# A two-layer encoder trunk: four weight units per arriving tile, residual and power matrices on VectorE, a fourth pair of gate banks

## The chip, the cores and the metric

The kernel runs on one core of a Trainium2 chip. The metric is the device time of one execution in microseconds (us). A profile of one execution gives when each engine worked, and on what. The engines are PE (TensorE, the matrix multiplier), DVE (VectorE), ACT (ScalarE), POOL (GpSimd) and SP (SyncE, which here only issues DMAs). "PEld" is PE's weight load, which overlaps its matmuls.

## The reference, cut to what matters

The input is x, 512 positions of 1024 features, in float32. There are two layers. Each layer has three stages, each of them a sandwich of norms around a block, added to the residual h:

```python
h = h + 0.5 * rms_norm(swiglu(rms_norm(h, g[0]), gate1, up1, down1), g[1])   # D_FF = 2816
h = h +       rms_norm(mixer (rms_norm(h, g[2])), g[3])
h = h + 0.5 * rms_norm(swiglu(rms_norm(h, g[4]), gate2, up2, down2), g[5])
swiglu(x) = (silu(x @ w_gate) * (x @ w_up)) @ w_down
```

The mixer projects 1024 features to 1796 columns. From these come a sliding-window attention with rotary positions (8 query heads, q, k, v named qa, ka, va), a complex diagonal state-space layer (16 groups of 16 channels, 64 states each, input columns us, called SSM below), and a forgetting attention (4 heads, qc, kc, vc, fc). Their outputs are normed and multiplied by w_out. The state-space layer needs matrices of powers of its eigenvalues; they depend on parameters alone, and the kernel works them out during the first feed-forward stage of the layer ("set-up").

## The kernel before, in words

The activations are kept transposed: a tile is 128 features by 512 positions, and hT holds the residual as 8 such tiles. A **unit** is a weight block of 1024 rows by 128 columns (8 blocks of 128 by 128; the down projection has units of 1408 rows). To keep float32 accuracy each weight is split into a high part and a low part, and so is each activation tile; a product takes three matmuls (high by high, high by low, low by high). A unit of 8 blocks is thus 24 matmuls of 128x512, all into one PSUM bank.

The way of a unit n: SP loads it into one of 4 raw slots (it waits until the unit that was there is split); ACT copies it to the high part (`split`, L842, after the unit that used this slot for split weights is multiplied); DVE subtracts to get the low part (`low`, L1273, which raises the semaphore w_split); PE multiplies it (`unit_x`, L469 to L471, after w_split). There are two slots for split weights (wh, wl) and one extra (whx, wlx, on the memory of the tiles sig and full). Each engine runs its instructions in the order written; the order of the splits among the other work of ACT and DVE is written out by hand.

A feed-forward stage has 44 gate and up units (22 pairs, one pair for each of 22 tiles of the inside), then 16 down units. For each pair f DVE and ACT together work out silu(gate) * up: `silu` is a chain that goes to and fro between DVE (L1341, L1345, L1348, L1350) and ACT (three functions at L917 to L921, one at L923), then `times_up` (L1355) frees the pair of banks (gu_free), ACT writes the high part of the result (`high`, L927) and DVE the low part (`low_h`, L1362). Three pairs of banks are used at the start of a stage and two after it. One `low` stands behind the silu of each of the tiles 0 to 2; from then on (`four`) a tile has two, one ahead of silu and one behind it.

At the end of a stage `post_norm` works through the 8 tiles: DVE multiplies the output tile by the norm (L1331), POOL adds it to the residual (`residual`, L1846; the first tile is added by DVE, L1334), ACT makes the high part of the next stage's input (`pre_norm`, L871), DVE the low part (`x_low`, L1288). As the tiles come, PE multiplies each with two units (`first_two`, L491 to L496): 6 matmuls per tile. Units 2 and on follow as whole units. The next norm's sum of squares (`pre_sum`, L504 on PE) is multiplied midway in unit 3; its root (L855, L857) is what silu of tile 0 waits for.

The set-up runs on POOL (`ssm_setup`): small operations first, then 6 of 128x1024 for the input matrix bbd, then the tables rotc and dec, then 6 of 128x1024 for the output matrix cad, all through `times` (L1724 to L1732). PE and ACT have six set-up steps (`ssm_matrix`, transposes and 64 small matmuls; copies on ACT) behind the units named in STEP_UNIT; step 5 (the 64 matmuls, L537) waits for the copy of step 4, which stands in ACT's order three units behind the unit of step 4.

In the mixer nine column tiles are projected ahead, the SSM's input matmuls (`ssm_in`, L644) follow the seventh of them, DVE turns and scans their result (L1509, L1519), POOL multiplies it by rotc (L1868 on), and `ssm_out` (L655, L660: 96 small matmuls) waits for that, ahead of attention step 2 of 32. In attention step 30 and 31 ACT and DVE split the first two units of the output projection, whose two banks (OUT) are freed tile by tile (y_used, L1313, L1316). Around the change these lines set the order:

```python
for d in range(KD + 2):                       # post_norm on DVE, before
    if d < KD: V.tensor_tensor(y(d), y(d), rstd, ALU.mult)
    if d == 0: V.tensor_tensor(hT[:, 0, :], hT[:, 0, :], y(0), ALU.add)
    if d >= 2 and more: x_low(s + 1, d - 2)
for f in range(3):                            # start of a gate/up stage on DVE, before
    silu(fn, gu_pair(f), ...)
    low_unit(n0 + 5 + f, gu_slot(5 + f, f_ffn))
    times_up(fn, f % 2, gu_pair(f), n0 + 2 * f + 1)
```

Of the kernel before, what the change touches and what calls it, by code (L numbers as in the profile page):

```python
# [7 lines left out]
F32 = mybir.dt.float32  # L8
# [33 lines left out]
STEP_UNIT = {12: 1, 13: 2, 14: 3, 15: 4, 18: 5}  # L42
SET_J = 6
# [15 lines left out]
EXTRA = 2  # L59
# [5 lines left out]
        ("kc0", KC0), ("vc0", VC0), ("qc0", QC0), ("kc1", KC0 + P), ("vc1", VC0 + P), ("qc1", QC0 + P)]  # L65
TILE = {name: m for m, (name, _) in enumerate(COLS)}
N_COLS = len(COLS)
N_AHEAD = TILE["kc0"]
IN_BANK0 = (0, 4, 6, 8)
IN_BANK1 = (1, 5, 7) + tuple(range(N_AHEAD, N_COLS))  # L70
# [13 lines left out]
def bank_of(m):  # L84

    return (0, IN_BANK0.index(m)) if m in IN_BANK0 else (1, IN_BANK1.index(m)) if m in IN_BANK1 else (m, None)


def gu_slot(u, q):

    return q if u == 0 else EXTRA if u == 1 else (u + 1 + q) % 2


def in_slot(u):

    return (1, EXTRA, 0, EXTRA)[u] if u < 4 else (u + 1) % 2


def down_slot(i, q):

    return (i + 1 + q) % 2


def out_slot(i):

    return (i + 1) % 2


def first_slot(pi, i):

    return in_slot(i) if pi == 1 else gu_slot(i, pi // 2)


def gu_pair(f):

    return f if f < 3 else (f + 1) % 2
# [36 lines left out]
def build(nc, x, norm_gains, ffn1_gate, ffn1_up, ffn1_down, w_in, swa_sinks, lam_re, lam_im, log_dt,  # L153
# [8 lines left out]
    with ExitStack() as ctx:  # L162
# [43 lines left out]
        with ExitStack() as setup:  # L206
# [16 lines left out]
            zeros = at("zeros", [P, SEQ])  # L223
            dskT = at("dskT", [P, GROUPS])
            dtmp = at("dtmp", [P, GROUPS, 16])
        qa = sb("qa", [P, SWA_PAIRS, SEQ])
# [19 lines left out]
        sb("tmat_rest", [P, 2, SEQ])  # L246
        rot = sb("rot", [P, 4, SEQ])
# [10 lines left out]
        PROJ, S_BANK, PT_BANK, PV_BANK, Y_BANK = (0, 1, 2, 3), (2, 3), 4, 0, (5, 7)  # L258
        SET_BANK = (6, 7)
# [50 lines left out]
        z_bbd = sem("ssm_input_powers_ready")  # L310
# [58 lines left out]
        def w_high(slot, k0, k1):  # L369
            return whx[:, k0:k1, :] if slot == EXTRA else wh[:, slot, k0:k1, :]  # L370

        def w_low(slot, k0, k1):
            return wlx[:, k0:k1, :] if slot == EXTRA else wl[:, slot, k0:k1, :]

        def w_tile(t, slot, k):
            return (whx if t is wh else wlx)[:, k, :] if slot == EXTRA else t[:, slot, k, :]


# [71 lines left out]
        def _(pe):  # L450
# [16 lines left out]
            def three(bank, slot, kw, kx, first, last):  # L467

                pe.matmul(bank, w_tile(wh, slot, kw), xh[:, kx, :], start=first, stop=False)  # L469
                pe.matmul(bank, w_tile(wh, slot, kw), xl[:, kx, :], start=False, stop=False)  # L470
                return pe.matmul(bank, w_tile(wl, slot, kw), xh[:, kx, :], start=False, stop=last)  # L471
# [10 lines left out]
            def first_two(n, banks, xn, ks, slots):  # L482

                for k in ks:
# [4 lines left out]
                    for i in range(2):  # L489
                        bank = ps[banks[i]][:, :]  # L490
                        pe.matmul(bank, w_tile(wh, slots[i], k), xh[:, k, :], start=(k == 0), stop=False)  # L491
                        pe.matmul(bank, w_tile(wl, slots[i], k), xh[:, k, :], start=False, stop=False)

                    pe.wait_ge(x_rdy, xn * KD + k + 1)
                    for i in range(2):
                        mm = pe.matmul(ps[banks[i]][:, :], w_tile(wh, slots[i], k), xl[:, k, :], start=False,  # L496
                                       stop=(k == KD - 1))
                        if k == KD - 1:
                            mm.then_inc(unit_done, 1)

# [14 lines left out]
            def ssm_matrix(l, step):  # L515
# [9 lines left out]
                elif step <= 4:  # L525
                    pe.wait_ge(z_bbd, l + 1)
# [17 lines left out]
            def ffn(l, base_gu, base_down, f_ffn, d_base):  # L544
# [5 lines left out]
                first_two(n0, (0, 1), l * 4 + STAGE_X[pi], range(KD), [gu_slot(i, f_ffn) for i in range(2)])  # L550
                for u in range(2, 8):
                    f = u // 2
                    if u == 6:

                        pe.wait_ge(gu_free, tiles + 3)
                    unit_x(n0 + u, gu_slot(u, f_ffn), ps[2 * gu_pair(f) + u % 2][:, :],
                           midway=pre_norm(l * 3 + pi) if u == 3 else None)
                    if u == 4 and f_ffn == 0:
                        ssm_matrix(l, 0)

                def four(j, step_of):
                    for i in range(4):
                        if i % 2 == 0:

                            pe.wait_ge(gu_free, j * 2 + (tiles + i // 2 + 1))
                        unit_x(j * 4 + (n0 + i), gu_slot(4 + i, f_ffn), ps[2 * gu_pair(4 + i // 2) + i % 2][:, :])
                        if i in step_of:
                            ssm_matrix(l, step_of[i])

                if f_ffn == 0:  # L570
                    for j in range(2, SET_J):
                        four(j, {u - 4 * j: step for u, step in STEP_UNIT.items()})
                with pe.Fori(2 if f_ffn else SET_J, KF // 2) as j:
                    four(j, {})

                def down_pair(j, peeled):
                    for i in range(4):
# [9 lines left out]
                        slot = down_slot(i, f_ffn)  # L587
# [12 lines left out]
            def mixer(l):  # L600
# [8 lines left out]
                def project(m, midway=None):  # L609
# [3 lines left out]
                    for h in range(nu):  # L613
                        unit_x(base + u0 + h, in_slot(u0 + h), ps[PROJ[b]][:, :], h * (KD // nu), KD // nu, midway)

                def project_half(m, half):
# [6 lines left out]
                    for k in range(half * (KD // 2), (half + 1) * (KD // 2)):  # L623
                        mm = three(ps[PROJ[b]][:, :], in_slot(u), k, k, k == 0, k == KD - 1)
# [12 lines left out]
                def ssm_in():  # L637

                    pe.wait_ge(mat_ld, (l + 1) * 48)
                    pe.wait_ge(u_ld, (l + 1) * (16 * CL))  # L640
                    for t in range(ST):
# [117 lines left out]
                first_two(base, PROJ, l * 4 + STAGE_X[1], range(KD), [in_slot(i) for i in range(2)])  # L759
                for m in range(2, N_AHEAD):  # L760
# [1169 lines left out]
```

## Time and profile before

| what | value |
|---|---|
| time, median of 3 runs | 2119.14 us (2118.96 to 2119.75) |
| time of the profiled execution | 2122.53 us, its span 2120.7 us |
| PE | 1986.1 us busy, 94% of the span, 8966 matmuls |
| DVE | 1128.5 us busy, 53% |
| ACT | 881.7 us busy, 42% |
| POOL | 328.8 us busy, 16% |
| mean granted clock of PE | 0.961 of full speed |
| DMA | 188.43 MB, mean 89 GB/s |

An engine's busy time says how long instructions ran on it, not that it ran without holes: matmuls overlap, and a busy PE at half clock does half the work. The view of windows gives the same for a stretch, with the clock; the view of waits says what ended the idle time of an engine.

### The profile page before, as it was taken

The page shows a single profiled execution, that of the slowest core. Times are in us where ns is not written, and L with a number is a line of the kernel's source. Part 1 is how long each engine was busy: PE and PEld are TensorE (multiplying, and loading weights), DVE is VectorE, ACT ScalarE, POOL GpSimd, SP SyncE. Part 2 cuts the span into 40 slices and gives each one's busy share as a digit, 9 for nine tenths or more (in the row PEclk, how much of TensorE's full clock was granted, in tenths as well). Part 3 has the DMA queues.
Part 4 walks back from the last instruction along what each step waited for, and adds up shares of the span by engine and source line. Part 5 has one row for each costly group of instructions (what it writes and reads, how often), then busy time and mean ns, then how long its engine had stood idle before and what let it go on. Part 6 is the DMA issues. An engine that isn't in the chain of part 4 may idle for free.

```text
span 2120.7 us, 25155 instructions
## 1 busy us (share of the span) xinstructions
PE 1986.1 (94%) x8966; PEld 1583.2 (75%) x8966; DVE 1128.5 (53%) x1523; ACT 881.7 (42%) x1398; POOL 328.8 (16%) x475
## 2 busy tenths in 40 slices
PE   5889999988998999999989999998899889999996
PEld 4678888767666788888767788886776667888885
DVE  4665553285655655552376555425745476555423
ACT  4444442253653544442244444323545445444321
POOL 5831000033000100000088300002220020000002
PEclk9999999998999999999999899999979999999998
DMA  5233343251203233333323433333411122333321
GB/s 163 70 116 100 94 115 95 58 182 41 51 20 90 60 99 99 93 111 96 88 76 89 117 103 101 104 91 124 110 26 35 50 74 85 99 99 100 106 82 40
DMA packets 330419, 188.43 MB, mean 89 GB/s; under 512 B 6980, under 2 KB 325416, under 8 KB 329320
## 3 DMA queue, kind: packets, MB, share of 16 engines
q1 hardware_dynamic: 324520, 168.65, 27.6%
q0 software_dynamic: 5824, 18.79, 3.2%
q8 instruction: 45, 0.74, 0.2%
q14 instruction: 30, 0.25, 0.0%
HBM read 175.72 MB, written 11.67 MB: 88 GB/s over the span
## 4 chain that ended last, share of the span: by engine, by line
PE 75%; DVE 12%; ACT 8%; issue 3%; POOL 1%; DMA 0%; SPq 0%; POOLq 0%; DVEq 0%; ACTq 0%
PE ps L469 15%; PE ps L471 15%; PE ps L470 15%; PE ps L592 7%; PE ps L591 7%; PE ps L590 7%; DVE wl L1273 2%; DVE yF L1331 1%; ACT wh L842 1%; DVE xl L1288 1%; PE ps L730 1%; DVE yM L1331 1%; DVE sig L1345 1%; DVE sig L1350 1%; DVE sig L1348 1%
## 5 line engine op out<-in xcount | busy, mean ns | idle before, releaser
L469 PE MATMUL ps<-xh,wh 128*128 128x512 f32 x1640 | 655.1, 399 | 34.3 <-DVE wl L1273 27.6
L1273 DVE TENSOR_TENSOR wl<-raw,wh 128x1024 fp32r<-128x1024 f32 (+2 forms) x280 | 377.3, 1349 | 552.1 <-ACT wh L842 550.8
L471 PE MATMUL ps<-xh,wl 128*128 128x512 f32 x1640 | 646.9, 394 | 0.0
L470 PE MATMUL ps<-xl,wh 128*128 128x512 f32 x1640 | 646.9, 394 | 0.0
L842 ACT ACTIVATE wh<-raw 128x1024 fp32r<-128x1024 f32 (+2 forms) x280 | 314.5, 1125 | 464.4 <-PE ps L592 334.7
L469 PEld LDWEIGHTS ps<-xh,wh 128*128 128x128 f32 x1640 | 313.1, 191 | 109.0 <-DVE wl L1273 26.6
L471 PEld LDWEIGHTS ps<-xh,wl 128*128 128x128 f32 x1640 | 312.6, 191 | 66.7
L470 PEld LDWEIGHTS ps<-xl,wh 128*128 128x128 f32 x1640 | 312.8, 191 | 65.4 <-issue 1.4
L592 PE MATMUL ps<-Hh,wl 128*128 128x512 f32 x704 | 277.7, 394 | 0.0
L591 PE MATMUL ps<-Hl,wh 128*128 128x512 f32 x704 | 275.9, 392 | 0.0
L590 PE MATMUL ps<-Hh,wh 128*128 128x512 f32 x704 | 274.2, 390 | 0.4
L1846 POOL TENSOR_TENSOR hT<-hT,yF 128x512 f32<-128x512 f32 x28 | 44.8, 1614 | 741.7 <-DVE yF L1331 741.7
L590 PEld LDWEIGHTS ps<-Hh,wh 128*128 128x128 f32 x704 | 132.2, 188 | 31.1 <-DVE wl L1273 2.1
L591 PEld LDWEIGHTS ps<-Hl,wh 128*128 128x128 f32 x704 | 132.2, 188 | 30.6
L592 PEld LDWEIGHTS ps<-Hh,wl 128*128 128x128 f32 x704 | 132.6, 188 | 26.6
L927 ACT ACTIVATE Hh<-full 128x512 f32 (+1 forms) x88 | 55.6, 632 | 221.7 <-DVE full L1355 221.7
L1345 DVE SCALAR_TENSOR_TENSOR sig<-sig 128x512 f32<-128x512 f32 x88 | 65.8, 748 | 130.8 <-ACT sig L921 130.8
L917 ACT ACTIVATE sig<-sig 128x512 f32<-128x512 f32 x88 | 55.7, 632 | 152.6 <-DVE sig L1341 152.6
L1348 DVE TENSOR_TENSOR sig<-sig 128x512 f32<-128x512 f32 x88 | 65.9, 749 | 61.4 <-ACT sig L923 61.4
L923 ACT ACTIVATE sig<-sig 128x512 f32<-128x512 f32 x88 | 55.6, 632 | 71.7 <-DVE sig L1345 71.7
L1851 POOL DMA_DIRECT2D vmat<-ssm_v x2 | 1.1, 560 | 482.8 <-DVEq L1307 482.8
L1350 DVE TENSOR_TENSOR sig<-sig,rstd 128x512 f32<-128x512 f32 x88 | 66.7, 758 | 3.0
(280 smaller groups left out, 2073.2 us busy)
## 6 DMA issues: line engine op xcount, KB each, us to landing
raw<-in_ffn_gate SPq DMA_DIRECT2D x88, 512.0 KB, 3.9
raw<-in_ffn_up SPq DMA_DIRECT2D x88, 512.0 KB, 3.8
raw<-in_ffn_down SPq DMA_DIRECT2D x64, 704.0 KB, 4.6
raw<-in_w_in SPq DMA_DIRECT2D x28, 512.0 KB, 4.1
raw<-in_w_out SPq DMA_DIRECT2D x16, 512.0 KB, 3.6
yF<-in_x SPq DMA_DIRECT2D x1, 2048.0 KB, 9.8
ssm_t<-zeros POOLq DMA_DIRECT2D x8, 256.0 KB, 5.4
ssm_c<-cad POOLq DMA_DIRECT2D x2, 1024.0 KB, 4.9
```

Of the source, the lines that this page charges most:

```text
L469: pe.matmul(bank, w_tile(wh, slot, kw), xh[:, kx, :], start=first, stop=False)
L470: pe.matmul(bank, w_tile(wh, slot, kw), xl[:, kx, :], start=False, stop=False)
L471: return pe.matmul(bank, w_tile(wl, slot, kw), xh[:, kx, :], start=False, stop=last)
L590: pe.matmul(bank, wh[:, slot, k, :], Hh[:, f, :], start=(f == 0), stop=False)
L591: pe.matmul(bank, wh[:, slot, k, :], Hl[:, f, :], start=False, stop=False)
L592: mm = pe.matmul(bank, wl[:, slot, k, :], Hh[:, f, :], start=False, stop=(f == KF - 1))
L842: act.activation(w_high(slot, 0, nk), raw[:, slot4, 0:nk, :], ACT.Copy).then_inc(w_hi, 1)
L917: act.activation(e, g, ACT.Abs).then_inc(si_a, 1)
L1273: V.tensor_tensor(w_low(slot, 0, nk), raw[:, slot4, 0:nk, :], w_high(slot, 0, nk).bitcast(F32), ALU.subtract).then_inc(w_split, 1)
L1345: V.scalar_tensor_tensor(e, g, 0.0, e, ALU.min, ALU.subtract).then_inc(si_v, 1)
L1348: V.tensor_tensor(e, g, e, ALU.mult).then_inc(si_v, 1)
L1350: V.tensor_tensor(e, e, rstd[:, :], ALU.mult).then_inc(si_v, 1)
```

## The change: what it does

- Nothing is removed from the mathematics; the matmuls stay the same in number and shape.
- The residual additions move from POOL to DVE (`post_norm`); POOL's `residual` is gone.
- `first_two` at the start of the stages becomes `first_four`: units 0 to 3 (in the mixer us0, us1, fc, ka) are multiplied with each arriving tile, in the order of FIRST. (The output projection keeps `first_two`.) The norm's sum moves from midway in unit 3 to midway in unit 4. Slots for split weights are added on the memory of qa (whq) and of rot (whr).
- The start of a gate/up stage has four tiles ahead of the loop: a low behind silu of tiles 0 and 1, and ahead of silu of tiles 2 and 3; pairs 2 and 3 of banks are used once each.
- The 12 operations of 128x1024 move from POOL's `times` to DVE, one behind each of the units 10 to 21 (`powers_step`). The set-up steps stand behind other units; POOL's own set-up in layer 1 waits for the pre-norm's root.
- In the mixer vc0 and kc0 change places, low 6 moves ahead, `ssm_in` and what follows come one unit later, `ssm_out` at attention step 4 instead of 2, the GELU steps two later. `ssm_in` waits also for the rotated qa0.
- The third unit of the output projection is split together with the first two.

```diff
-STEP_UNIT = {12: 1, 13: 2, 14: 3, 15: 4, 18: 5}
-SET_J = 6
+STEP_UNIT = {12: 0, 15: 1, 16: 2, 17: 3, 18: 4, 20: 5}
+POWER_AT = 10
+SET_J = 7
+FIRST = (((0,), (0, 1, 2)), ((1,), (0, 1, 2)), ((0, 1), (3,)), ((2,), (0, 1, 2, 3)), ((3,), (0, 1, 2, 3)),
+         ((4,), (0, 1, 2, 3)), ((5,), (0, 1, 2, 3)), ((6, 7), (0,)), ((6, 7), (1,)), ((6, 7), (2,)), ((6, 7), (3,)))
...
+def gu_slot(u):
+    return (0, X_SIG, 1, X_QA)[u] if u < 4 else u % 2
+def in_slot(u):
+    return (0, X_SIG, X_QA, X_QA, 1)[u] if u < 5 else (u + 1) % 2
+def out_slot(i):
+    return (1, 0, X_ROT)[i] if i < 3 else i % 2
+def gu_pair(f):
+    return f if f < 4 else f % 2
...
+            def first_four(cols, xn):
+                seen = set()
+                for ks, us_ in FIRST:
+                    for u in us_:
+                        if u not in seen:
+                            seen.add(u)
+                            pe.wait_ge(w_split, cols[u][0] + RAW_SLOTS + 1)
+                    for k in ks:
+                        pe.wait_ge(x_hi, xn * KD + k + 1)
+                        for u in us_:
+                            bank = ps[u][:, :]
+                            pe.matmul(bank, w_tile(True, cols[u][1], k), xh[:, k, :], start=(k == 0), stop=False)
+                            pe.matmul(bank, w_tile(False, cols[u][1], k), xh[:, k, :], start=False, stop=False)
+                        pe.wait_ge(x_rdy, xn * KD + k + 1)
+                        for u in us_:
+                            mm = pe.matmul(ps[u][:, :], w_tile(True, cols[u][1], k), xl[:, k, :], start=False, stop=(k == KD - 1))
+                            if k == KD - 1:
+                                mm.then_inc(unit_done, cols[u][2])
...
+                first_four([(n0 + i, gu_slot(i), 1) for i in range(4)], l * 4 + STAGE_X[pi])
+                for u in range(4, 8):
+                    if u == 6:
+                        pe.wait_ge(pre_r, l * 3 + pi + 1)
+                    unit_x(n0 + u, gu_slot(u), ps[2 * gu_pair(u // 2) + u % 2][:, :],
+                           midway=pre_norm(l * 3 + pi) if u == 4 else None)
...
             def post_norm(s):                                  # ACT
...
                 root(ps[POST_BANK][:, :], D_MODEL, rstd[:, :], ln_rdy, s * 2 + 2, post_r)
+                if s + 1 < 3 * DEPTH:
+                    split_ahead(s + 1, fourth(s + 1))
...
+                for f in range(4):                             # ACT, start of a gate/up stage
+                    if f >= 2:
+                        split_unit(n0 + 6 + f, gu_slot(6 + f))
+                    sigmoid(tiles + f)
+                    if f < 2:
+                        split_unit(n0 + 6 + f, gu_slot(6 + f))
+                    if f == 0:
+                        act.wait_ge(unit_done, n0 + 3 + SPLIT_SLOTS + 1)
+                    high(tiles + f, f % 2, bass.ds(f, 1))
...
-                for d in range(KD + 2):                        # DVE, post_norm
+                for d in range(KD + 1):
                     if d < KD:
                         V.tensor_tensor(y(d), y(d), rstd[:, :], ALU.mult).then_inc(yn, 1)
-                    if d == 0:
-                        dve.wait_ge(yn, s * KD + 1)
-                        V.tensor_tensor(hT[:, 0, :], hT[:, 0, :], y(0), ALU.add).then_inc(h_new, 1)
-                    if d >= 2 and more:
-                        x_low(s + 1, d - 2)
+                        dve.wait_ge(yn, s * KD + d + 1)
+                        V.tensor_tensor(hT[:, d, :], hT[:, d, :], y(d), ALU.add).then_inc(h_new, 1)
+                    if d >= 1 and more:
+                        x_low(s + 1, d - 1)
+                    if d == 1 and more:
+                        low_ahead(s + 1, fourth(s + 1))
...
-                for f in range(3):                             # DVE, start of a gate/up stage
+                for f in range(4):
                     fn = tiles + f
                     dve.wait_ge(unit_done, n0 + 2 * f + SPLIT_SLOTS + 1)
+                    if f >= 2:
+                        low_unit(n0 + 6 + f, gu_slot(6 + f))
                     silu(fn, gu_pair(f), ...)
-                    low_unit(n0 + 5 + f, gu_slot(5 + f, f_ffn))
+                    if f < 2:
+                        low_unit(n0 + 6 + f, gu_slot(6 + f))
                     times_up(fn, f % 2, gu_pair(f), n0 + 2 * f + 1)
+                def powers_step(k):
+                    ch, pw, o = (bbar, pw_b, bbd) if k < 6 else (cT, pw_c, cad)
+                    c_r, c_i = (ch[:, ri, :, :].unsqueeze(2).to_broadcast([P, ST, CL, 16]) for ri in range(2))
+                    p_r, p_i = (pw[:, ri, :, :].unsqueeze(3).to_broadcast([P, ST, CL, 16]) for ri in range(2))
...
+                        if set_up and 0 <= 4 * j + i - POWER_AT < 12:
+                            powers_step(4 * j + i - POWER_AT)
...
-SSM_IN_AHEAD, TURN_AHEAD, SSM_OUT_AT = 6, 9, 2
+SSM_IN_AHEAD, TURN_AHEAD, SSM_OUT_AT = 7, 10, 4
```

## Rows read from the trace of the kernel before

**Rows 1.** Waits of PE: what it waited for, us in total, times, longest.

```profile
PE ps L469 <- DVE wl L1273: 27.6, 11, 5.9
PE ps L491 <- ACT xh L871: 17.9, 3, 10.1
```

**Rows 2.** Windows: stretch, length, busy us (count) per engine, PE clock, DMA.

```profile
28.13:299.46 271.33, 256.89 (x1143) 210.35 (x1144) 160.51 (x185) 124.33 (x175) 91.34 (x162) 0.96 0.35 103
683.03:934.42 251.39, 246.98 (x1058) 200.67 (x1059) 153.27 (x190) 122.86 (x167) 11.26 (x7) 0.98 0.31 90
1061.42:1336.67 275.25, 262.30 (x1143) 212.96 (x1143) 168.39 (x190) 126.54 (x177) 109.72 (x182) 0.95 0.34 98
683.03:700.52 17.49, 15.12 (x48) 10.17 (x49) 16.89 (x15) 6.11 (x9) 11.26 (x7) 0.85 0.04 12
426.61:487.90 61.29, 57.90 (x287) 44.34 (x288) 50.88 (x60) 30.82 (x45) 18.17 (x17) 0.95 0.53 156
500.57:517.30 16.73, 16.73 (x97) 14.86 (x97) 0.00 (x0) 0.00 (x0) 0.00 (x0) 0.50 0.00 1
```

**Rows 3.** Timeline, stage boundary: start us, us, engine, operation, tiles, count, [idle before].

```profile
681.48 0.69 DVE L1334 TENSOR_TENSOR hT<-hT,yM 128x512 f32<-128x512 f32 x1
684.99 1.76 DVE L1331 TENSOR_TENSOR yM<-yM,rstd 128x512 f32<-128x512 f32 x1
686.67 0.74 DVE L1288 SCALAR_TENSOR_TENSOR xl<-hT,prm,xh 128x512 fp32r<-128x512 f32 x1
...
686.93 1.62 POOL L1846 TENSOR_TENSOR hT<-hT,yM 128x512 f32<-128x512 f32 x1 [0.73 <-DVE yM L1331]
```

**Rows 4.** Timeline of PE in units 5 and 6 of that stage.

```profile
720.18 0.39 PE L469 MATMUL ps<-xh,wh 128*128 128x512 f32 x1
720.86 0.39 PE L469 MATMUL ps<-xh,wh 128*128 128x512 f32 x1
725.60 0.50 PE L469 MATMUL ps<-xh,wh 128*128 128x512 f32 x1 [1.85 <-DVE wl L1273]
```

**Rows 5.** Timeline of DVE: silu of tile 0, start of tile 1, then the low of unit 10.

```profile
711.19 0.69 DVE L1341 TENSOR_TENSOR sig<-ps,rstd 128x512 f32<-128x512 f32 x1 [2.65 <-ACT rstd L857]
716.73 1.22 DVE L1273 TENSOR_TENSOR wl<-raw,wh 128x1024 fp32r<-128x1024 f32 x1
717.87 0.68 DVE L1355 TENSOR_TENSOR full<-ps,sig 128x512 f32<-128x512 f32 x1
718.70 0.69 DVE L1341 TENSOR_TENSOR sig<-ps,rstd 128x512 f32<-128x512 f32 x1
...
745.45 1.22 DVE L1273 TENSOR_TENSOR wl<-raw,wh 128x1024 fp32r<-128x1024 f32 x1 [1.76 <-ACT wh L842]
```

**Rows 6.** Timeline: DVE's low and POOL's power step in layer 0's set-up.

```profile
58.89 2.37 POOL L1727 TENSOR_TENSOR bbd<-bbar,pw_b 128x1024 f32<-128x1024 f32 x1
...
61.73 3.35 DVE L1273 TENSOR_TENSOR wl<-raw,wh 128x1024 fp32r<-128x1024 f32 x1
```

**Rows 7.** Groups of DVE by line: shapes, count, busy us, mean ns, idle before.

```profile
L1519 DVE TENSOR_TENSOR_SCAN gst<-dec,rot 128x512 f32<-128x512 f32 x4 | 4.7, 1210 | 0.0
L1457 DVE TENSOR_TENSOR us<-ps,rstd 128x512 f32<-128x512 f32 x4 | 4.4, 1097 | 8.8 <-ACT rstd L857 8.5
```

**Rows 8.** Timeline of DVE in the mixer; at L1499 the operand ones is broadcast.

```profile
466.80 1.23 DVE L1273 TENSOR_TENSOR wl<-raw,wh 128x1024 fp32r<-128x1024 f32 x1
...
470.02 1.22 DVE L1499 TENSOR_TENSOR_SCAN full<-ones,full 32x512 f32<-32x512 f32 x1
...
488.44 2.33 DVE L1519 TENSOR_TENSOR_SCAN gst<-dec,rot 128x512 f32<-128x512 f32 x2
```

**Rows 9.** Timeline: PE at the third unit of the output projection.

```profile
642.90 0.50 PE L469 MATMUL ps<-xh,wh 128*128 128x512 f32 x1 [3.23 <-DVE acc L1316]
```

**Rows 10.** Timeline, the last residual.

```profile
2099.11 9.65 DVE L1331 TENSOR_TENSOR yF<-yF,rstd 128x512 f32<-128x512 f32 x7
2100.07 11.03 POOL L1846 TENSOR_TENSOR hT<-hT,yF 128x512 f32<-128x512 f32 x7 [363.50 <-DVE yF L1331]
```

More of the change, by code:

```diff
@@ L467, in three @@
             def three(bank, slot, kw, kx, first, last):
-                pe.matmul(bank, w_tile(wh, slot, kw), xh[:, kx, :], start=first, stop=False)
-                pe.matmul(bank, w_tile(wh, slot, kw), xl[:, kx, :], start=False, stop=False)
-                return pe.matmul(bank, w_tile(wl, slot, kw), xh[:, kx, :], start=False, stop=last)
+                pe.matmul(bank, w_tile(True, slot, kw), xh[:, kx, :], start=first, stop=False)
+                pe.matmul(bank, w_tile(True, slot, kw), xl[:, kx, :], start=False, stop=False)
+                return pe.matmul(bank, w_tile(False, slot, kw), xh[:, kx, :], start=False, stop=last)
             def unit_x(n, slot, bank, k0=0, nk=KD, midway=None):
@@ L949, in four @@
                         else:
+                            if i == 3 and free is not None:
+                                act.wait_ge(z_done, free)
                             high(f + tiles, 1 - i // 2, bass.ds(f, 1))
@@ L952, in four, with steps @@
                             ssm_matrix(l, step_of[i])
+                def steps(j):
+                    return {u + 3 - 4 * j: step for u, step in STEP_UNIT.items()} if f_ffn == 0 else {}
+                four(2, steps(2), 2)
                 if f_ffn == 0:
-                    for j in range(2, SET_J):
-                        four(j, {u + 3 - 4 * j: step for u, step in STEP_UNIT.items()})
-                    act.wait_ge(z_done, l + 1)
-                with act.Fori(2 if f_ffn else SET_J, KF // 2) as j:
+                    for j in range(3, SET_J):
+                        four(j, steps(j), 0, l + 1 if j == SET_J - 1 else None)
+                with act.Fori(3 if f_ffn else SET_J, KF // 2) as j:
                     four(j, {})
@@ L1382, in four @@
+                def four(j, i0=0, set_up=False):
+                    for i in range(i0, 4):
                         n = j * 4 + (n0 + i)
-                        low(n, i, gu_slot(4 + i, f_ffn), KD)
+                        low(n, i, gu_slot(4 + i), KD)
                         f = j * 2 + (i // 2 - 1)
                         fb = 1 - i // 2
-                        b = gu_pair(3 + i // 2)
+                        b = 1 - i // 2
                         if i % 2 == 0:
@@ L1680, in mixer @@
                 out_last(l, l * (3 * KD) + KD + 7, yM[:, 7, :], 7, 1.0, OUT[1], 3)
-            for i in range(3):
+            for i in range(4):
                 low_ahead(0, i)
@@ L1838, in _ @@
             pool.wait_ge(s_small, 32)
-            def residual(s, y):
-                for d in range(1, KD):
-                    await_(yn, s * KD + d + 1)
-                    if d == 1:
-                        await_(h_new, (s + 1) * KD + 1)
-                    G.tensor_tensor(hT[:, d, :], hT[:, d, :], y(d), ALU.add).then_inc(h_new, 1)
             for l in range(DEPTH):
```

303 lines of the change are left out of this document (148 added, 155 removed).

## The prediction, made before the changed kernel was run

> **What bounds the kernel now.** I read the stages first, by windows, because a mean over the span hides where PE is late. A unit is 24 matmuls, eight times the 0.68 us from one first matmul of a block to the next [rows 4], so 5.44 us; a gate/up stage has 44 of them, 239.4 us, and 0.5 for the norm's sum. The plain second stage lasts 251.4 [rows 2], so it loses 11.6. The first stages also hold some 5.4 us of set-up matmuls; they last 271.3 and 275.3 and lose 26 and 30 [rows 2]. From there to the next stage's start PE runs without holes. The waits then say who is late: PE waits 27.6 us in all for the low parts of weights and 17.9 for the first tiles of a stage [rows 1].
>
> At a boundary the reader is to see one pattern. DVE's multiplication takes 1.76 us and POOL's addition 1.62 beside it [rows 3]; a tile comes every 2.35, from one to the next of these. Two units use 6 x 0.227 = 1.36 us of PE per tile. The first 48 matmuls take 17.5 us instead of 10.9; of the 6.6 lost, 0.15 x 17.5 = 2.6 is the clock (1.2 instead of 2.4 GHz after the hole at the boundary), the rest waits for tiles [rows 2].
>
> After that the chain silu, low, times_up decides. Tile 0 starts at 711.2, tile 1 at 718.7 [rows 5]: 7.5 us with one low in it, and each such low feeds one unit of 5.44. Unit 6 therefore waits until 725.6 [rows 4].
>
> **The change part by part.** Times T+ count from a stage's first matmul (683.0 in the example). I take the hole ahead of T as unchanged: the first tile goes the same way, and the added splits fill ACT's idle time before it.
>
> *Tiles.* DVE now does mult, add and x_low, some 0.69 + 0.69 + 0.67 = 2.05 us per tile [rows 3] with POOL quiet. PE wants 12 x 0.227 = 2.72, so no tile is waited for. Units 0 to 3 end at T+24.4 (21.8 and 2.6 for the clock). Before, with 17.5 + 2 x 5.44, it was T+28.4. That is 4.0 gained per boundary at this point, if it is kept.
>
> *The four tiles ahead of the loop.* This is where I expect it to be given back. The norm's sum comes at T+27.1, midway in unit 4; before it came at 17.5 + 5.44 + 2.72 = 25.7 and silu at T+28.2 [rows 5], 2.5 later. So silu of tile 0 starts at T+29.6. Low 6 ends 5.54 + 1.22 later, T+36.4; low 7 at T+43.9; times_up of tile 1 at T+44.5. For tiles 2 and 3 the low stands ahead of silu, and its split waits for times_up and ACT's `high`: 1.76 us idle and 1.22 for the low itself [rows 5]. With silu and times_up (6.2) a tile is 9.1 us, still with one low. Low 8 ends at T+47.5, low 9 at 56.6, low 10 at 65.7, low 11 (behind silu again) at 72.4. Without holes PE would start unit 10 at T+24.4 + 0.5 + 6 x 5.44 = 57.5 and unit 11 at 62.9. It is thus 9.5 late at unit 11, and 2.6 and some 1.2 for a clock that falls again after such holes (as in the stage before) make 13.3 against 11.6. From unit 12 PE is the slower one. Plain second stages: 1.7 us slower each, +3.4.
>
> *First stages.* Now POOL does no 128x1024 operation. Beside one (2.37) a low took 3.35 instead of 1.22 [rows 6]; that cost goes, and these stretches were the difference of 14 and 18 us between first and second stages. But each of the units 10 to 21 gets a power step on DVE. The trace has none there, so I bound it. Nearest row for size and operands is a low, 1.22. Upper end: an operation of 128x512 that writes scattered takes 1.10 instead of 0.69 [rows 7], which makes 2.04 at 1024. The steps write in order and only read repeated operands, and a scan with a repeated operand takes 1.22, one without 1.21 [rows 7, 8]; I take 1.22. None can cost less than nothing, since something is added.
>
> [...]
>
> Is a step hidden? A pair of tiles' units takes PE 10.9. DVE's chain for it is 1.76 + 1.22 + 5.54 + 1.14 + 0.6 = 10.25; two steps of about 1.15 hide partly in the 1.76 and make about 11.45. No cover is left: each of some five pairs adds 0.6, and ACT's copies of set-up steps 0 and 2 add 1.1 and 0.6 in the chain. Low 21 comes at T+132. Step 5 of the set-up stands ahead of unit 21 and now waits for the copy of step 4, three units behind unit 18, so behind times_up of tile 9: T+134. Ideal is T+24.4 + 0.5 + 17 x 5.44 + 5 x 0.35 = 119. So 15 lost there, 2.6 before and some 2.5 for the clock around step 5: 20.1. In layer 0 the fourth split ahead starts PE 1.1 later, but within more of the recovered clock: 20.4. Against 26 and 30 the gain is 5.6 and 9.9.
>
> *Mixer.* Units end at T+24.4 here too, but the next norm's root is again at T+29.6. Behind it DVE has us, cosr, fc and the rotation of ka before low 7; before, that low started at T+40.2 [rows 8], with low 6 (1.2) in the way and the root at the same point. So low 7 is ready at T+39.8 and PE, which wants it at 35.8, waits 4 us and loses some 2 in clock. The ninth tile ends at T+59 to 61; before 61.3 [rows 2]. The scan started 0.5 us after that end (488.44 against 487.90) because it waited only for the eighth tile; now it waits for the ninth: 5.9 later. From scan to `ssm_out` it is 12.1 [rows 2, 8], perhaps 11 with DVE quiet. `ssm_out` would start at T+76 to 78, before T+74, with two attention steps more behind it, worth about 4.5. It runs at half clock, 16.7 us [rows 2], and what follows must recover. I take 0 for both mixers (bounds -3 and +3 each). The GELU steps, two later, feed a matmul at attention step 19, eight steps behind them; I cost them at nothing.
>
> *Output projection.* Unit 2 waits until 642.9, and for acc, not for its weights [rows 9]: the bank. With the split out of the way its release comes some 1.6 earlier. The third low stands in front of the last norms of the attention, +1.15. Together -0.45 per layer, -0.9.
>
> *Tail.* POOL's seven additions last 11.0, until 2111.1 [rows 10]. On DVE seven pairs of 1.36, from the second multiplication at 2099.1 [rows 10], end at 2108.6: -2.5.
>
> What is moved past queues: SP's loads keep their order and wait for the same lows; POOL's DMAs for the SSM matrices are freed from `residual` and were not waited for.
>
> **The sum.** +3.4 - 5.6 - 9.9 + 0 - 0.9 - 2.5 = -15.5. In the profiled execution 2122.5 becomes 2107.0; the median of the runs is 3.4 lower, so I put the difference on it: 2103.6 us.
>
> **The rivals.**
>
> 1. *DVE's chain doesn't bind.* Then only the clock is lost at a stage's start: second stages gain 11.6 - 4 = 7.6 each, first ones 19 and 23, mixers 3 each: -65 with the rest, 2054. For it: the tiles' cover is real (2.05 against 2.72). Against: the 7.5 and 9.1 us per low are sums of rows. Chance 0.07.
> 2. *`ssm_out` keeps the full clock.* It ran at 1.2 GHz for 16.7 us though PE had matmuls in all of it [rows 2]. If the stall ahead of it shrinks below what lets the clock fall, it takes half, 8.4 less per layer: 2087. Together with a somewhat shorter chain 2080 to 2095. Chance 0.14. The Trainium skill ("TensorE: Matmul & The Clock Gate", Part 1) has the clock return once PE is busy; the trace disagrees for this stretch, which is why I don't count it.
> 3. *Slower: the power steps cost 2.04 us or are stretched by POOL's tables.* They stand in a chain without slack, so each 0.82 more is PE's: 24 x 0.82 = 19.7, which gives 2123. It decides from 1.22 + 15.5 / 24 = 1.87 us per step. For it: a low took 3.35 beside POOL [rows 6], and in layer 1 POOL's tables start later. Against: POOL's operations there are small, and the reads are in order. With it, or with mixers at their bad end, above 2123.4: chance 0.12.
> 4. *The gains cancel* (mixers at +3, a longer stall at step 5): 2115 to 2123. Chance 0.12.
>
> **How the numbers follow.** My own case, 2095 to 2115, has 0.55. The range leaves out rival 1 and the lower half of rival 2, and the upper end of rival 3: 2084 to 2121. A measurement here tells 0.2% (4.2 us) from no change: faster 0.76, same 0.12, slower 0.12.
>
> **What would show it.** Right: at T+ the first 96 matmuls in 24.4 us without a wait for xl; PE waiting for wl at units 6, 7, 9, 10 and 11, the longest at 10 (3.6); power steps of 1.22; a hole of about 3 us ahead of L537's matmuls; second stages 253 us, first ones 265; a hole of 4 us at the mixer's eighth unit; `ssm_out` at clock 0.5. Wrong: second stages below 248, or power steps near 2, or a mixer front shorter by more than 3.

## The result and the profile after

The changed kernel takes 2146.5 us (median of 4 runs, 2141.0 to 2149.5), the kernel before beside it 2119.1: ratio 1.0127, 95% interval 1.011 to 1.0144. It is slower by 27 us where I had forecast 15.5 less. The profiled execution took 2141.0 us with a span of 2139.2, at the low end of its runs, so the table below accounts for 18.5 us of difference and not for all 27. A "hole" is a stretch between two stages in which PE has next to nothing to do.

From the start of each piece on PE in both traces, the changed kernel less the kernel before, in us:

| piece | layer 0 | layer 1 | forecast for both |
|---|---|---|---|
| first matmul of the kernel | +1.1 | | in the next row |
| first gate/up stage | -4.8 | -8.2 | -15.5 |
| **hole between down stage and mixer** | **+11.7** | **+12.1** | **0** |
| **mixer, first matmul to output projection** | **+5.8** | **+4.7** | **0** |
| output projection, to the next stage | -3.1 | -1.5 | -0.9 |
| second gate/up stage | +1.5 | +1.8 | +3.4 |
| tail | | -2.6 | -2.5 |

The two bold rows are 34.3 us, the distance between -15.5 and +18.5 but for 0.3; the other rows add up to -15.8. The windows of the changed kernel that answer to [rows 2]: layer 0's first stage, the hole, the mixer's front, the SSM output, layer 0's second stage, layer 1's first stage.

```profile
29.18:295.74 266.56, 256.37 (x1143) 209.45 (x1143) 158.13 (x196) 122.51 (x174) 55.35 (x143) 0.97 0.35 100
417.02:434.60 17.58, 1.98 (x6) 0.52 (x4) 4.83 (x8) 4.77 (x8) 3.42 (x4) 0.65 0.89 304
434.60:496.50 61.90, 58.14 (x287) 46.87 (x288) 46.01 (x62) 28.86 (x43) 5.23 (x9) 0.91 0.34 88
513.19:528.50 15.31, 15.31 (x98) 13.66 (x96) 3.10 (x8) 2.20 (x8) 0.00 (x0) 0.54 0.12 34
693.72:946.58 252.86, 245.81 (x1059) 201.46 (x1059) 150.85 (x197) 121.82 (x166) 0.00 (x0) 0.98 0.31 90
1073.62:1340.63 267.01, 255.96 (x1142) 208.56 (x1143) 167.55 (x209) 124.93 (x176) 67.57 (x156) 0.97 0.35 100
```

In the second line no engine is busy for even a third of the time, while the DMA share is 0.89 at 304 GB/s, which points to a transfer. The waits of PE, answering to [rows 1]:

```profile
PE ps L537 <- ACT xh L922: 43.0, 5, 16.0
PE ps L493 <- DVE wl L1317: 36.4, 21, 3.8
```

The first counts five starts of a stage. In the kernel before PE stood idle at the same five for 3.8 to 3.9 us each, 19.1 in all. But xh is only whom PE waited for; who held ACT stands one step further back, in the timeline of that hole (start us, us, engine):

```profile
419.62 17.23 SPq L425 DMA_DIRECT2D raw<-in_w_in  x5
...
422.54 0.69 DVE L1378 TENSOR_TENSOR hT<-hT,yF 128x512 f32<-128x512 f32 x1
432.78 1.06 ACT L891 ACTIVATE wh<-raw 128x1024 fp32r<-128x1024 f32 x1 [12.40 <-DMA raw<-in_w_in]
433.75 1.32 ACT L922 ACTIVATE xh<-hT,prm 128x512 fp32r<-128x512 f32 x2
...
434.60 0.77 PE L537 MATMUL ps<-xh,wh 128*128 128x512 f32 x1 [15.60 <-ACT xh L922]
```

The first two residual tiles are there at 423.2. ACT's next instruction is the split of the mixer's fourth weight unit, `ka` (unit 4 in SP's count, as `fc` comes in two halves), and it waits 12.4 us for its weights to land; `xh` is queued behind it. The DMA issues of 419 to 420 us say why it is late (KB each, us from issue to landing):

```profile
vmat<-ssm_v POOLq DMA_DIRECT2D x1, 1024.0 KB, 6.8
cmat<-ssm_c POOLq DMA_DIRECT2D x1, 1024.0 KB, 9.0
cosr<-const SPq DMA_DIRECT2D x1, 512.0 KB, 3.9
raw<-in_w_in SPq DMA_DIRECT2D x1, 512.0 KB, 13.1
gluw<-in_ssm_glu_w SPq DMA_DIRECT2D x1, 256.0 KB, 4.3
```

SP's program has `mixer_params` ahead of the load of unit 4. It waits for the down stage's last bank and then queues `cosr` and `gluw`, and from 419.3 to 420.9 us POOL issues 3 MB (`tmat`, also 1 MB, follows the two above). All this was so before the change. The kernel before made the same load at the same point, and it was as slow (timeline, then issues of 423 to 424 us):

```profile
423.32 9.48 SPq L401 DMA_DIRECT2D raw<-in_w_in  x3
```

```profile
raw<-in_w_in SPq DMA_DIRECT2D x1, 512.0 KB, 13.0
```

It landed about 10 us after PE had begun the mixer at 426.6, and nobody wanted it before. The change moved its reader ahead of the first tile and left the load where it was.

The Trainium skill ("DMA: Bandwidth & Descriptors", Specifications) gives 435 GB/s as the ceiling of the path into SBUF. The trace agrees, as its windows stay just under that:

```profile
421.00:424.00 3.00, 0.00 (x0) 0.00 (x0) 2.17 (x4) 0.00 (x0) 1.71 (x1) 0.72 1.02 392
424.00:427.00 3.00, 0.00 (x0) 0.00 (x0) 0.00 (x0) 0.00 (x0) 0.00 (x0) 0.50 1.02 418
427.00:430.00 3.00, 0.00 (x0) 0.00 (x0) 0.00 (x0) 0.00 (x0) 0.00 (x0) 0.50 1.04 423
```

### The profile page after: what moved, and what is told of

It is laid out like the page before. It is cut to its first block, busy times and chain, and to the rows that moved or that the text cites. A ratio compares the mean times of both kernels' runs of the same rounds, so it can differ in the third digit from the quotient of the medians.

```text
span 2139.2 us, 24999 instructions
## 1 busy us (share of the span) xinstructions
PE 1981.6 (93%) x8966; PEld 1588.3 (74%) x8966; DVE 1119.8 (52%) x1589; ACT 879.9 (41%) x1398; POOL 199.4 (9%) x409
## 4 chain that ended last, share of the span: by engine, by line
PE 75%; DVE 11%; ACT 9%; issue 3%; DMA 2%; SPq 0%; DVEq 0%; ACTq 0%
PE ps L493 13%; PE ps L495 13%; PE ps L494 13%; PE ps L640 7%; PE ps L639 7%; PE ps L638 7%; DVE wl L1317 3%; PE ps L537 2%; PE ps L538 2%; PE ps L542 2%; ACT wh L891 2%; DMA raw<-in_w_in 1%; PE ps L779 1%; PE ps L728 1%; ACT sig L974 1%
## 5 line engine op out<-in xcount | busy, mean ns | idle before, releaser
L493 PE MATMUL ps<-xh,wh 128*128 128x512 f32 x1536 | 617.2, 402 | 36.4 <-DVE wl L1317 36.4
L1317 DVE TENSOR_TENSOR wl<-raw,wh 128x1024 fp32r<-128x1024 f32 (+1 forms) x272 | 359.6, 1323 | 546.1 <-ACT wh L891 545.4
L494 PE MATMUL ps<-xl,wh 128*128 128x512 f32 x1536 | 607.9, 396 | 0.0
L495 PE MATMUL ps<-xh,wl 128*128 128x512 f32 x1536 | 607.4, 395 | 0.0
L891 ACT ACTIVATE wh<-raw 128x1024 fp32r<-128x1024 f32 (+1 forms) x272 | 306.8, 1130 | 493.2 <-PE ps L640 334.7
L495 PEld LDWEIGHTS ps<-xh,wl 128*128 128x128 f32 x1536 | 294.1, 191 | 63.0
L494 PEld LDWEIGHTS ps<-xl,wh 128*128 128x128 f32 x1536 | 294.7, 192 | 61.3 <-issue 1.4
L1391 DVE SCALAR_TENSOR_TENSOR sig<-sig 128x512 f32<-128x512 f32 x88 | 61.0, 693 | 135.2 <-ACT sig L974 135.2
L1394 DVE TENSOR_TENSOR sig<-sig 128x512 f32<-128x512 f32 x88 | 61.5, 699 | 61.4 <-ACT sig L976 61.4
L1109 ACT ACTIVATE probT<-ps 128x256 f32<-128x256 f32 (+3 forms) x64 | 31.1, 486 | 99.2 <-PE ps L756 98.9
## 6 DMA issues: line engine op xcount, KB each, us to landing
ssm_t<-evict POOLq DMA_DIRECT2D x8, 256.0 KB, 4.4
ssm_v<-evict POOLq DMA_DIRECT2D x8, 256.0 KB, 2.7
```

The source lines that it names most:

```text
L493: pe.matmul(bank, w_tile(True, slot, kw), xh[:, kx, :], start=first, stop=False)
L494: pe.matmul(bank, w_tile(True, slot, kw), xl[:, kx, :], start=False, stop=False)
L495: return pe.matmul(bank, w_tile(False, slot, kw), xh[:, kx, :], start=False, stop=last)
L891: act.activation(w_high(slot, k0, nk), raw[:, slot4, 0:nk - k0, :], ACT.Copy).then_inc(w_hi, 1)
L1317: V.tensor_tensor(w_low(slot, k0, nk), raw[:, slot4, 0:nk - k0, :], w_high(slot, k0, nk).bitcast(F32), ALU.subtract).then_inc(w_split, 1)
L1391: V.scalar_tensor_tensor(e, g, 0.0, e, ALU.min, ALU.subtract).then_inc(si_v, 1)
```

## The experiments

The first four start from the changed kernel, of which the profiled run took 2141.0 us and the median of four runs 2146.5; the expectations count from the first. Times are medians. Ratios are to the kernel before, run on the same chip in the same series (2119.4, 2121.2 and 2122.7 us in the three series).

**Which transfer, and why late.** The load issued first:

```
-                    if u0 == RAW_SLOTS:        # SP: mixer_params, then units 4, 5, ...
+                    if u0 == RAW_SLOTS + 1:    # SP: unit 4, mixer_params, then units 5, ...
                         mixer_params(l)
```

> The changed kernel with one edit on SP: the load of the mixer's input unit 4 (the fourth weight tile of the four that multiply each arriving tile) is issued ahead of mixer_params, which waits for the last bank of the down stage and then queues cosr and gluw. Theory (the late load): in the changed kernel this load is issued 2.6 us after the down stage's last matmul and lands 13.1 us later; ACT's split of it stands ahead of the first xh, so the hole ahead of the mixer is 17.6 and 18.0 us. Issued ahead, it lands beside the down stage and the hole is 5.8 to 7 us, as at the feed-forward boundaries: 11 to 12 us less at each of two, about 2118 us (2116 to 2121) against 2141 for the changed kernel. Rival (the added splits: ACT and DVE have three more splits around the post-norm's root, and these hold xh back by themselves): the wait for raw goes but the hole stays above 10 us, 2125 or more. The attention part stays as it is in either.

2118.9 us, ratio 1.0001 (0.9989 to 1.0013). Both holes are 5.8 us, from 17.6 and 18.0, and the wait at the top of PE's list, over five stage starts, is back at its old size; ACT's split of `ka` no longer waits for its weights (PE's waits, then ACT's timeline):

```profile
PE ps L537 <- ACT xh L922: 19.1, 5, 3.8
```

```profile
423.75 1.04 ACT L891 ACTIVATE wh<-raw 128x1024 fp32r<-128x1024 f32 x1
```

The rival falls with it: all the added splits are in place (a half unit and `ka`, two more than before and not three, as I had written), and the hole is that of the kernel before. They do fill ACT's idle time; I had counted their own time and not their input.

The other way to the same transfer, SP's order kept and POOL's 3 MB held back:

```
-                await_(y_used, l * (3 * KD) + KD + 2)
+                await_(w_split, l * U_LAYER + U_IN + 4 + RAW_SLOTS + 1)
                 pool.dma_start(vmat...)
```

> The changed kernel with SP's order left alone, but POOL's three loads of 1 MB (vmat, cmat, tmat) issued only once unit 4's split is ready. It asks what makes the load of unit 4 take 13.1 us: its place behind cosr and gluw, or the 3 MB beside it. Theory (shared DMA engines: they are at a share of 1.0 and 390 to 420 GB/s over the hole): unit 4 then shares them with 0.75 MB only, lands 3 to 4 us after its issue and the hole falls from 17.6 to 8 to 9.5 us, some 17 us less in all, about 2123 us (2119 to 2128). Rival (the queue or the transfer's own shape sets its time): it lands 10 us or more after the issue whatever POOL does, and the time stays at 2138 to 2143.

2128.1 us, ratio 1.0046 (1.003 to 1.0063). The holes are 10.8 and 10.1 us, the landing 6.4:

```profile
raw<-in_w_in SPq DMA_DIRECT2D x1, 512.0 KB, 6.4
```

So POOL's transfers account for 6.7 of the 13.1 us; I had put 9 to 10 on them. What is left of the hole goes with the place behind `cosr` and `gluw` and with an issue that waits for the down stage's end; no run parts these two. This load needed an earlier place, not a quieter neighbourhood.

**The attention loop.** What PE waited for in the first 75 us behind the mixer's front:

```profile
PE ps L756 <- DVE prob L1623: 3.6, 2, 2.4
PE ps L728 <- ACT stat L1094: 3.6, 1, 3.6
PE ps L682 <- ACT probT L1109: 2.0, 1, 2.0
```

DVE's timeline at that place shows what is in front of the late `prob` (L1551 to L1317 belong to the projected tile, L1702 to L1706 to the GELU, L1601 is the next row maximum):

```profile
542.53 1.40 DVE L1551 SCALAR_TENSOR_TENSOR kf<-ps,rstd 64x512 f32<-64x512 f32 x2
544.65 1.23 DVE L1317 TENSOR_TENSOR wl<-raw,wh 128x1024 fp32r<-128x1024 f32 x1 [0.72 <-ACT wh L891]
545.79 0.68 DVE L1702 TENSOR_TENSOR sig<-u 128x512 f32<-128x512 f32 x1
546.51 0.43 DVE L1703 TENSOR_SCALAR sig<-sig 128x512 f32<-128x512 f32 x1
546.97 0.69 DVE L1704 TENSOR_TENSOR sig<-sig,u 128x512 f32<-128x512 f32 x1
547.70 0.43 DVE L1706 TENSOR_SCALAR sig<-sig 128x512 f32<-128x512 f32 x1
548.16 0.69 DVE L1601 TENSOR_REDUCE stat<-ps 128x2 f32<-128x512 f32 x1
```

A projected tile is taken up two steps behind its projection, in steps 2, 6, 10 and so on. GELU_AT = (4, 7) avoided those steps; (6, 9) does not. The edit is `GELU_AT = (7, 11)`.

> The changed kernel with GELU_AT = (7, 11) in place of (6, 9): the GELU's first half no longer stands in step 6, where DVE also makes the two kf tiles and a low half (5 us of work ahead of the next row maxima). Theory (this pile makes the pause at 547 to 556 us, 2.5 and 2.0 us of PE waiting for prob and probT and then 4 us at half clock): the pause goes in both layers, 3 to 5 us each, 2141 less 6 to 10 = 2131 to 2135 us. Rival (the pause comes from ssm_out at step 4 of the loop in place of 2, which leaves less work behind it): the pause stays within 1 us wherever the GELU is, 2139 to 2142.

2129.7 us, ratio 1.0049 (1.003 to 1.0068). The mixer up to its output projection takes 202.2 and 201.8 us against 206.7 and 208.5. In the same stretch of PE's waits, 499 to 575 us, L682 is gone and the late `prob` is down to

```profile
PE ps L756 <- DVE prob L1623: 1.3, 1, 1.3
```

That is 4.5 and 6.7 us less, 11.2 together, against a loss of 10.5. `ssm_out` stayed at step 4, so its place was not the cause. The size is less sure than the cause: this stretch took 204.8 to 210.4 us in the six passes with GELU_AT = (6, 9) (the changed kernel, e1_load_first, e2_mats_late) and 198.2 to 203.6 in the ten with (7, 11) and no filling (e3_gelu_later to e7_no_powers), which don't overlap, and the medians fell by 16.8 us.

**Both.**

> Both edits, the load of unit 4 ahead of mixer_params and GELU_AT = (7, 11). Theory: the two losses are in different places and add up, 2141 less 22 to 24 less 6 to 10 = 2107 to 2113 us, faster than the kernel before (2119) by 0.3 to 0.6%. Rival (the time given back here is lost again at a later wait, for instance SSM output at half clock or the output projection's splits): 2116 or more.

2102.9 us, ratio 0.993 (0.9913 to 0.9947): below the expected 2107, and faster than the kernel before. From median to median the two edits give 27.6 and 16.8 us, and 43.6 together, so they add up. Two edits of one line each, neither of them in the part that the change is named for, are the difference between +27 and -16 us.

**The four-unit start.** In the feed-forward stages of e4_both the old start is put back; the mixer keeps the new one:

```
-                first_four([(n0 + i, gu_slot(i), 1) for i in range(4)], l * 4 + STAGE_X[pi])
-                for u in range(4, 8):
+                first_two(n0, (0, 1), l * 4 + STAGE_X[pi], range(KD), [gu_slot(i) for i in range(2)])
+                for u in range(2, 8):
...
+                           midway=pre_norm(l * 3 + pi) if u == 3 else None)
```

> e4_both with the four gate/up stages started as in the kernel before: two units multiply each arriving tile, units 2 and 3 follow whole, and the norm's sum is multiplied in the middle of the fourth unit. All else (residual on DVE, power steps on DVE, four bank pairs) stays. It takes the new kernel's title change away from these stages. Theory (the chain of low halves sets a second stage's length, and it starts 1.3 us earlier with two units because the norm's sum comes earlier): the four-unit start brought nothing here and each stage is 0 to 2 us shorter without it, 2095 to 2103 us. Rival (the arriving tiles set it: with two units the fourth unit ends at T+28.3 in place of T+24.5): each stage is 2 to 4 us longer, 2111 to 2119.

2102.1 us, ratio 0.9908 (0.989 to 0.9927), which overlaps that of e4_both. The stages tell more than the total: second stages 252.5 us with two units, 252.9 with four; first stages 270.2 and 270.0 with two, 266.6 and 267.1 with four. In the second stages the four-unit start is thus worth nothing, as expected.

The first stages need care. Layer 0's took 266.6 to 266.7 us in four traces of this same code and 269.9 and 270.0 in two others, e1_load_first and e3_gelu_later, which change nothing in it. What differs there is the granted clock, and with it PE's waits for low halves, 7.1 and 8.7 us (e4_both, then e1_load_first; the clock is the third number from the end):

```profile
29.75:296.33 266.58, 256.34 (x1143) 209.26 (x1144) 158.06 (x196) 122.53 (x174) 57.10 (x143) 0.97 0.35 100
29.25:299.19 269.94, 258.19 (x1142) 211.17 (x1143) 158.05 (x196) 122.71 (x174) 56.82 (x143) 0.96 0.34 98
```

So the 3.6 us of layer 0 prove nothing. Layer 1's first stage took 267.0 to 267.1 in all six traces, and there the four-unit start is worth 3.0 us, which is what the rival had for every stage. Why there and not in the second stages is open.

**The power steps.** The twelve steps of a layer on DVE are replaced by four writes of zeros, so this kernel leaves out the power matrices and its outputs are not the reference's:

```
-                    step[k % 6]().then_inc(z_vd, 1)
+                    if k % 6 in (2, 3):
+                        V.memset((o_r, o_i)[k % 6 - 2], 0.0).then_inc(z_vd, 1)
+                    else:
+                        dve.sem_inc(z_vd, 1)
```

> e4_both with the 12 power steps on DVE (1.22 us each) left out, but for 4 writes of zeros; the SSM's matrices and so the outputs are then other than the reference's. It measures what DVE's power steps cost in the two first stages, 266.6 and 267.1 us against 252.9 and 253.3 of the second stages; the set-up's matmuls and transposes on PE (some 5.4 us) and the split kept behind them stay. Theory (my step: the powers stand in DVE's chain but the PE hole they make is some 3 us at set-up step 5, the rest is PE's own set-up work and ACT's evictions): 1 to 4 us shorter per stage, 2095 to 2101 us. Rival (power steps delay the low halves of all units 10 to 21, at most 14.7 us of DVE work per stage): 6 us or more per stage, below 2091.

2094.0 us, ratio 0.9863 (0.9847 to 0.988). The first stages are 263.9 and 263.2 us, so 2.7 and 3.9 shorter, within the theory; the second stages and the holes are as in e4_both. That is 6.6 us, the whole difference between the two profiled executions (2104.3 and 2097.7 us). The medians differ by 9 (the total is 1 us below the theory's range), and what they have beyond 6.6 is within the scatter of executions: mixers differ by up to 5.5 us between profiled executions though nothing was changed there (from first matmul to the next stage 250.5 to 256.0 over e4 to e7), and layer 0's first stage by 3.4. Prices can thus be read from second stages and from layer 1's first stage, where traces of the same code agree within 0.4 us.

**Where the second stages lose their time.** The norm's sum is drawn forward on all engines:

```
+                    if norm is not None and us_ == (2,):          # PE, in first_four
+                        norm()
...
-                    if d == 3:                                    # ACT, in pre_norm
+                    if d == (3 if pi == 1 else 7):
                         split_ahead(s, fourth(s) + 1)
...
+                if pi != 1:                                       # behind the root
+                    split_ahead(s, fourth(s) + 2)
...
-                pre_sum(s, 0, 4)                                  # DVE, in ffn
-                low_ahead(s, 4)
-                pre_sum(s, 4, KD)
-                low_ahead(s, 5)
+                pre_sum(s, 0, KD)
+                low_ahead(s, 4)
```

The low half of unit 5 goes into tile 0's silu.

> e4_both (2103 us) with the pre-norm's sum drawn forward in the four gate/up stages: ACT makes all eight squares before the split of unit 4, DVE adds them up before that unit's low half, PE multiplies the sum inside first_four (ahead of unit 2's last two tiles) and no longer in the middle of the fifth unit, and ACT's root stands ahead of the split of unit 5. Theory (my step on the norm: the first silu tile waits for the root, T+29.8 us in the stage, and the PE holes of 1.8 + 1.8 + 3.7 us that follow in a second stage, 2.2 + 1.0 + 3.7 in a first, all come from that late start of the chain of low halves): the root comes 4 to 5 us earlier and each stage is 3.5 to 6 us shorter, 2103 less 14 to 24 = 2079 to 2089 us. Rival (the holes come from the pace of the chain, 9.3 to 10.2 us a tile against 10.9 of PE, and so only move): under 1 us per stage, 2099 or more.

2091.4 us, ratio 0.9859 (0.984 to 0.9878), the lowest of this study, but not the 2079 to 2089 of the theory. Second stages:

```profile
669.35:919.04 249.69, 245.15 (x1059) 201.38 (x1059) 151.00 (x197) 122.14 (x166) 0.00 (x0) 0.98 0.31 91
1693.23:1942.99 249.76, 245.23 (x1058) 201.46 (x1059) 150.97 (x197) 122.13 (x166) 0.00 (x0) 0.98 0.31 91
```

They are 3.2 us shorter, just short of the 3.5 expected; of the first stages one is 3.9 shorter and the other 0.3 longer. In e9_all, which has the same first stages, they are 0.5 shorter and 0.3 longer, so the norm's early sum is worth 3.2 us in each second stage and nothing sure in the first ones; of the 11.5 us between the medians it explains 6.4. DVE's timeline shows why a stage gains no more. Silu of tile 0 starts at T+24.2, 5.6 us earlier than in e4_both, but the low half of unit 6 only 3.2 earlier, because ACT's split is now late:

```profile
693.56 0.69 DVE L1391 TENSOR_TENSOR sig<-ps,rstd 128x512 f32<-128x512 f32 x1 [1.28 <-ACT rstd L906]
...
701.52 1.23 DVE L1321 TENSOR_TENSOR wl<-raw,wh 128x1024 fp32r<-128x1024 f32 x1 [2.11 <-ACT wh L892]
```

**The clock in the SSM output.** PE is given work that nobody reads in its two pauses ahead of it:

```
+                    if s == 2:                    # ahead of scores(2)
+                        pe.wait_ge(v_rdy, l * 3 + 1)
+                        for k in range(20):
+                            pe.matmul(ps[PT_BANK][:, :], xh[:, k % 8, 0:P], xh[:, k % 8, :], start=True, stop=True)
+                    if s == 3:                    # ahead of turn(0)
+                        for k in range(8):
+                            pe.matmul(ps[PT_BANK][:, :], xh[:, k, 0:P], xh[:, k, :], start=True, stop=True)
```

> e4_both (2103 us) with 28 matmuls that nothing reads (xh by xh, 128x512, 0.23 us each at full clock, 6.4 us in all, into the bank of the turned scores before it is used), 20 ahead of the third scores, where PE stands still for 4.0 us, and 8 ahead of the first turn, where it waits 1.2 us. It asks whether these two pauses are what brings TensorE to half clock for the SSM output (51 or so instructions at 0.50, 15.3 us, in both kernels). Theory (my second rival, that the SSM output keeps full clock if PE is busy ahead of it): the granted clock stays at 1.00, the SSM output takes 7.7 to 8.5 us, and the run is 10 to 14 us shorter, 2089 to 2093. Rival (the SSM output's own small matmuls lower the clock, or the loop then waits for the scan from POOL in any case): the clock still falls to 0.50 within it, and the time is 2098 to 2106.

2099.3 us, ratio 0.9901 (0.9881 to 0.992). Windows: the pauses and their filling, the first 4.8 us of the SSM output, its rest.

```profile
491.00:500.20 9.20, 8.61 (x41) 6.61 (x40) 7.00 (x12) 4.23 (x19) 7.55 (x6) 1.00 0.00 0
500.20:505.00 4.80, 4.80 (x51) 4.26 (x51) 3.25 (x8) 2.33 (x8) 0.00 (x0) 1.00 0.30 89
505.00:513.90 8.90, 8.90 (x52) 7.92 (x51) 0.00 (x0) 0.00 (x0) 0.25 (x1) 0.50 0.05 13
```

PE comes to the SSM output at full clock, does 51 matmuls in 4.8 us, and then falls to half clock; the last idle time before the fall, 0.6 us, had ended 4.9 us earlier. In layer 1 it does 68 in 6.5 us before it falls:

```profile
1525.90:1532.39 6.49, 6.49 (x68) 5.75 (x66) 3.11 (x8) 2.19 (x8) 0.00 (x0) 1.00 0.28 81
1532.39:1537.50 5.11, 5.11 (x33) 4.52 (x33) 0.00 (x0) 0.00 (x0) 0.00 (x0) 0.50 0.01 3
```

In e4_both both SSM outputs are at half clock throughout, 16.7 us each; this is layer 0's:

```profile
501.61:518.26 16.65, 16.65 (x98) 14.78 (x97) 2.90 (x8) 2.02 (x8) 0.00 (x0) 0.50 0.11 31
```

With the pauses filled they take 13.1 and 11.6 us. So the pauses explain the half clock of the first 4.8 and 6.5 us, and not the rest: there the clock falls within the small matmuls (64 columns and fewer). The median is only 3.6 us lower. On the faster base:

> e5_norm_early (2091 us, 0.9859 of before) with the same 28 matmuls. Theory: as in e8_filled_pause, 10 to 14 us less, 2077 to 2081 us, since the norm's step and the clock of the SSM output lie in different stages. Rival (as above): 2087 to 2094.

2094.5 us, ratio 0.9872 (0.9853 to 0.989): no gain on e5_norm_early's 0.9859, and the clock falls within both SSM outputs here too. The filling isn't worth keeping.

## Why the prediction was wrong, by its own steps

- **"I take the hole ahead of T as unchanged: the first tile goes the same way, and the added splits fill ACT's idle time before it."** This failed, for 23.8 us. True at the three starts of feed-forward stages (5.7 to 5.8 us in both kernels), false at the two mixers. I costed the moved split by its engine time and did not ask when its input lands. The load's issue stood in the trace of before 3.3 us ahead of the first matmul, with 13.0 us to landing. I had written of SP only that its loads "keep their order and wait for the same lows"; that they kept their order was the fault.
- **Mixer, "I take 0 for both" (bounds -3 and +3).** It was +5.8 and +4.7. The front was nearly right: 61.9 us (59 to 61 forecast, 61.3 before), the hole before the eighth tile's unit 3.8 us (4 forecast), `ssm_out` at T+78.6 (76 to 78) and at half clock. "The GELU steps, two later ... I cost them at nothing" failed: I looked at who reads the GELU, not at what else DVE has in that step. e3_gelu_later shows it, and gives back the 10.5 us or more.
- **The four tiles ahead of the loop.** Right. The low halves of units 6 to 11 end at T+36.5, 44.0, 47.6, 56.8, 66.0 and 72.7; forecast 36.4, 43.9, 47.5, 56.6, 65.7, 72.4. PE waits 1.7, 1.6 and 3.6 us at units 7, 9 and 10, the longest where forecast; second stages 252.9 and 253.2, forecast 253.
- **First stages, "about 265".** 266.6 and 267.0, from forecasts of 265.7 and 265.4 that in layer 0 include the start, which came 1.1 later. A power step takes 1.22 us, the value taken; the wait for the set-up's copy is 2.4 us (some 3 forecast). What was off is 1.9 and 1.6 us of 20.

```profile
L1444 DVE TENSOR_TENSOR bbd<-bbar,pw_b 128x1024 f32<-128x1024 f32 x2 | 2.4, 1224 | 0.1
```

- **Output projection.** Forecast -0.9, measured -4.6. Unit 2's wait for its bank fell from 3.2 to 1.6 us as forecast, but the third low's +1.15 does not show: 52.4 and 52.5 us, from 54.0 in layer 1. Layer 0 gained 1.5 more because the kernel before ran it at a clock of 0.96 (55.5 us) and layer 1 at 1.00, with the same waits: luck of that trace.
- **Tail.** -2.6, forecast -2.5.
- **Rivals.** None had the cause. The slower one needed 1.87 us per power step and wasn't it. The second, `ssm_out` at full clock, is answered by e8_filled_pause: not even with the pauses filled. The rule that I cited there, of the Trainium skill ("TensorE: Matmul & The Clock Gate", Part 1), that the clock returns once PE is busy, does not hold for this stretch: 8.9 us wholly busy at 0.50. Busy is meant as the profile counts it, by how long instructions ran.
- **Readings.** Three slips changed no term of the sum. The 17.9 us "for the first tiles of a stage" [rows 1] include 10.1 at the kernel's own start. The POOL row set beside the low of 3.35 us [rows 6] had ended 0.5 us before it; the low ran beside POOL's next two, 2.57 and 3.36 us long. The terms of rival 1 add up to -66.6, not -65.
- **What would show it.** The signs named as right came out, the first stages and the mixer's front a little long, and the kernel was slower all the same: no sign looked at the hole ahead of a mixer.

With the two failed terms taken out by e4_both the kernel is at 2102.9 us, where the sum had it at 2103.6. Some of that agreement is luck, as the output projection and the mixers, -2.6 in that profile, make up for the first stages and the start.

## What to carry to other kernels

When an instruction is moved forward, price its inputs as well as its own time: find the DMA that feeds it, with its issue and landing in the old trace. A load that nobody waited for shows in no list of waits, however late it is. And where work is spread over numbered steps by hand, look at what else shares the step on that engine before moving anything by two.

## What was not expected of the hardware

- A load of 512 KB takes 3.8 us in the median of the gate units. The one of `ka` took 13.1 beside 3.75 MB more, and 6.4 without POOL's 3 MB.
- TensorE at full clock and wholly busy fell to half clock within a run of matmuls of 64 columns and fewer, in all four SSM outputs of e8_filled_pause and e9_all, and was back at full clock only 5.0 to 5.4 us after the last of them, with wider ones running.
- Layer 0's first stage took 262.7 us in e5_norm_early and 266.1 in e9_all, with the same code and the same 5.6 us of waits for low halves, at granted clocks of 0.97 and 0.96.
